# Experts in passes of 192 rows with a packed 64-row tail, and expert 0 prepared one stage earlier

### Which function is being tuned?

```python
def clamped_swiglu(h):
    x_glu, x_lin = h[..., ::2], h[..., 1::2]
    x_glu = jnp.minimum(x_glu, SWIGLU_LIMIT)
    x_lin = jnp.clip(x_lin, -SWIGLU_LIMIT, SWIGLU_LIMIT)
    return x_glu * jax.nn.sigmoid(SWIGLU_ALPHA * x_glu) * (x_lin + 1.0)
...
    logits = xt @ w_router + b_router
    top_vals, top_idx = lax.top_k(logits, TOP_K)            # 4 of 32
    gates = jax.nn.softmax(top_vals.astype(jnp.float32), axis=-1)
...
    def expert_block(args):
        toks, e = args
        hdn = xt[toks] @ w1[e] + b1[e]                      # 1024 -> 2048
        return clamped_swiglu(hdn) @ w2[e] + b2[e]          # 1024 -> 1024
```

### What was edited?

- A pass takes up to 192 rows: a block of 128 and a tail of 64. The number of passes of an expert is its rows over 192, rounded up. The condition for the second block stays "more than 128 rows left".
- The tail's 64 rounded rows and their 64 rests lie side by side in one stationary operand of 128 columns. Each k-tile of the tail then takes two matmuls (weights rounded, weights' rest) instead of three, and the two halves of the PSUM rows are added afterwards: ScalarE copies the lower half out, VectorE adds it into `h_tail`, and the output is added the same way.
- A PSUM bank of the hidden layer is given back after the instruction that reads it last (`bank`), and no longer after the gating is finished (`act`).
- The second set of row transposes of a pass stands at k = 6 of the first hidden chunk, before at k = 4. The rows' buffer is also given back at k = 6.
- Expert 0's first six weight pieces are loaded in the cross stage, and pass 0 is always expert 0's. Its rows are gathered there too, once the table is written.
- The plan row is formed by four transposes on TensorE and one copy, without DRAM.
- Several tensors move to a common layout (`Ahead`), without a change to the work on them.

```diff
-PASS = 256
-REGION = 1024
-MAX_PASSES = NE + SEQ * TOPK // PASS
+TAIL = 64
+PASS = P + TAIL
+REGION = -(-SEQ // PASS) * PASS
+MAX_PASSES = NE + SEQ * TOPK // PASS + 1
...
+ROWS = (P, TAIL)
+PIECES = [("w1", 0, 0), ("w1", 0, 1), ("w1", 1, 0), ("w1", 1, 1), ("w1", 2, 0), ("w1", 2, 1), ("w2", 0, 0),
+          ("w1", 3, 0), ("w1", 3, 1), ("w2", 1, 0), ("w2", 2, 0), ("w2", 3, 0)]
...
+def piece_of(a, e, q):
+    kind, c, half = PIECES[q]
+    if kind == "w1":
+        src = a["w1"][0].rearrange("e (k p) f -> e p k f", p=P)[bass.ds(e, 1), :, 4 * half:4 * half + 4, FW * c:FW * c + FW]
+        return src.rearrange("a p k f -> (a p) k f")
+    return a["w2"][0].rearrange("e (c k p) d -> e p c k d", k=GK, p=P)[bass.ds(e, 1), :, c, :, :].rearrange("a p k d -> (a p) k d")
+def slots_at(scratch, first_slot, b):
+    return scratch["slot_table"][bass.ds(first_slot + P * b, ROWS[b]), :]
+def gather_rows(pool, ahead, scratch, b):
+    return pool.indirect_dma_start(ahead.got[0:ROWS[b], b, :], None, scratch["rows"],
+                                   bass.IndirectOffsetOnAxis(ap=ahead.idx[0:ROWS[b], b, 0:1], axis=0),
+                                   bounds_check=SEQ - 1, oob_is_err=False)
...
+            sp.wait_ge(s["p"], len(groups))
+            for q in range(AHEAD):
+                sp.dma_start(whole(PIECES[q], ahead.raw[q][:, :]), piece_of(a, 0, q)).then_inc(s["ahead"], 16)
             sp.wait_ge(s["bias_parts"], 5)
             sp.dma_start(scratch["bias_parts"].rearrange("e q j n -> (e q) (j n)"), bias_parts[:, :, :].rearrange("p j n -> p (j n)")).then_inc(s["parts_out"], 16)
             for t in range(NT):
...
-            sp.wait_ge(s["plan"], 4)
-            sp.dma_start(scratch["plan"], plan[0:MAX_PASSES + 1, :]).then_inc(s["plan_out"], 16)
-            sp.wait_ge(s["plan_out"], 16)
-            sp.dma_start(plan_row[0:1, :], scratch["plan"].rearrange("(a p) c -> a (p c)", a=1)).then_inc(s["plan_in"], 16)
-            sp.wait_ge(s["plan_in"], 16)
+            sp.wait_ge(s["ahead"], 16 * AHEAD)
...
+            pool.wait_ge(s["p"], len(groups))
+            pool.memset(ahead.got[:, :, :], 0.0).then_inc(s["got_clear"], 1)
             enter(NT - 1)
             pool.wait_ge(s["table"], 16 * NT * TOPK)
+            for b in range(2):
+                pool.dma_start(ahead.idx[0:ROWS[b], b, :], slots_at(scratch, 0, b)).then_inc(s["idx"], 16)
+            pool.wait_ge(s["idx"], 32)
+            pool.wait_ge(s["got_clear"], 1)
+            for i in range(2):
+                pool.wait_ge(s[f"rows_out{i}"], 16 * HT)
+            for b in range(2):
+                gather_rows(pool, ahead, scratch, b).then_inc(s["got"], 16)
+            pool.wait_ge(s["got"], 32)
...
+            pe.wait_ge(s["plan"], 1)
+            pe.wait_ge(s["rT"], 2 * NT)
+            for c in range(4):
+                m = pe.transpose(ps[0][0:1, P * c:P * c + P], pv[:, c:c + 1], ident[:, :])
+            m.then_inc(s["plan_ps"], 1)
...
             col = lambda i: pv[:, i:i + 1]
-            total, expert, first, count, nth, rem, base = (col(i) for i in range(7))
+            expert, base, two, total, first, count, nth, rem = (col(i) for i in range(8))
             dve.wait_ge(s["carry"], NT)
-            then(dve.tensor_scalar(c_up, carry[:, :], float(PASS - 1), None, ALU.add))
-            then(dve.tensor_copy(pi[:, :], c_up))
-            then(dve.tensor_scalar(pi[:, :], pi[:, :], int(math.log2(PASS)), None, ALU.logical_shift_right))
-            then(dve.tensor_copy(n_pass, pi[:, :]))
+            then(dve.tensor_scalar(n_pass, carry[:, :], 0.0, None, ALU.is_gt))
+            then(dve.tensor_scalar(n_pass[:, 0:1], n_pass[:, 0:1], 1.0, None, ALU.max))
+            for k in range(1, REGION // PASS):
+                then(dve.scalar_tensor_tensor(n_pass, carry[:, :], float(k * PASS), n_pass, ALU.is_gt, ALU.add))
             then(dve.tensor_tensor_scan(n_cum, ones_e[:, :], n_pass, 0.0, ALU.mult, ALU.add))
...
+            then(dve.tensor_scalar(two, rem, float(P), None, ALU.is_gt))
+            dve.tensor_copy(total, n_cum[:, NE - 1:NE]).then_inc(s["plan"], 1)
+            dve.wait_ge(s["plan_ps"], 1)
+            dve.tensor_copy(plan_row[0:1, :].rearrange("a (p c) -> a c p", c=4),
+                            ps[0][0:1, :].rearrange("a (c p) -> a c p", c=4)[:, :, 0:MAX_PASSES + 1]).then_inc(s["plan_row"], 1)
...
+        uT = sb("uT3", [P, 2, KD, P], F32R)
+        uT_tail = sb("uT_tail", [P, KD, 2 * TAIL], F32R)
+        sig = sb("sig", [P, 4, FW // 2])
+        rest_half = sb("rest_half", [TAIL, FW])
+        h_tail = sb("h_tail", [TAIL, FW])
         lin = sb("lin", [P, 2, 2, FW // 2])
-        actT = sb("actT", [P, 2, 2, 2, GK, P], F32R)
+        actT = sb("actT", [P, 2, 2, GK, P], F32R)
+        actT_tail = sb("actT_tail", [P, 2, GK, 2 * TAIL], F32R)
...
-            e = plan_of(sp, 0, 0, NE - 1)
-            for q in range(AHEAD):
-                if q == 2:
-                    sp.wait_ge(s["got"], 32)
-                load(e, q)
...
         def _(pool):
+            pool.memset(ones3[:, :, :], 0.0).then_inc(s["cleared"], 1)
+            pool.memset(bias3[:, :], 0.0).then_inc(s["cleared"], 1)
             pool.memset(spare[:, :], 0.0).then_inc(s["cleared"], 1)
-            pool.memset(got[:, :, :], 0.0).then_inc(s["cleared"], 1)
-            pool.wait_ge(s["cleared"], 2)
+            pool.wait_ge(s["cleared"], 3)
+            pool.memset(ones3[0:3, 0, :], 1.0).then_inc(s["cleared"], 1)
+            pool.memset(ones3[0:3, 1, 0:TAIL], 1.0).then_inc(s["cleared"], 1)
+            pool.memset(lin[:, :, :, :], 0.0).then_inc(s["cleared"], 1)
+            pool.memset(y[:, :, :], 0.0).then_inc(s["cleared"], 1)
...
+            def gather_next(i):
+                first_slot = plan_of(pool, i + 1, 1, NE * REGION - PASS)
                 if not is_first(i):
                     pool.wait_ge(s["got"], 32 * i)
-                with nc.allow_non_contiguous_dma("256 row numbers"):
-                    pool.dma_start(idx[:, :, :], slots_at(first_slot)).then_inc(s["idx"], 16)
-                pool.wait_ge(s["idx"], 16 * i + 16)
+                for b in range(2):
+                    pool.dma_start(idx[0:ROWS[b], b, :], slots_at(scratch, first_slot, b)).then_inc(s["idx"], 16)
+                pool.wait_ge(s["idx"], 32 * i + 32)
+                pool.wait_ge(s["got_used"], i + 1)
                 if not is_first(i):
-                    pool.wait_ge(s["got_used"], i)
-                    pool.wait_ge(s["met"], 2 * i - 1)
+                    pool.wait_ge(s["met"], 2 * i)
                 met()
                 for b in range(2):
-                    gather_of(b)
+                    gather_rows(pool, ahead, scratch, b).then_inc(s["got"], 16)
...
+                for b in range(2):
+                    pool.dma_start(out_idx[0:ROWS[b], b, :], slots_at(scratch, first_slot, b)).then_inc(s["out_idx"], 16)
+                pool.wait_ge(s["out_idx"], 32 * i + 32)
...
-            gather(0)
-            pool.memset(ones3[:, :], 0.0).then_inc(s["cleared"], 1)
-            pool.memset(bias3[:, :], 0.0).then_inc(s["cleared"], 1)
-            pool.wait_ge(s["cleared"], 4)
-            pool.memset(ones3[0:3, :], 1.0).then_inc(s["cleared"], 1)
-            pool.memset(y[:, :, :], 0.0).then_inc(s["cleared"], 1)
...
+            def packed_product(ps, lhsT, rhs, start):
+                pe.matmul(ps, lhsT, rhs[0], start=start, stop=False)
+                return pe.matmul(ps, lhsT, rhs[1], start=False, stop=False)
...
                     if nb == 2 and c:
-                        pe.wait_ge(s["act"], 8 * i + (2 * c + b - 1))
+                        pe.wait_ge(s["bank"], 8 * i + (2 * c + b - 1))
                     elif nb == 1 and c >= 2:
-                        pe.wait_ge(s["act"], 8 * i + 2 * (c - 1))
+                        pe.wait_ge(s["bank"], 8 * i + 2 * (c - 1))
                     for k in range(KD):
                         if b == 0 and k % 4 == 0:
                             pe.wait_ge(s["lo"], NPIECE * i + (place("w1", c, k // 4) + 1))
                         hi, lo = parts_of("w1", c, k // 4)
-                        if c == 0 and b == 0 and nb == 2 and k == 4:
+                        if c == 0 and b == 0 and nb == 2 and k == 6:
                             row_transposes(i, 1, 1)
-                        m = product(bank[:, :], [uT[:, j, b, k, :] for j in range(2)], [hi[:, k % 4, :], lo[:, k % 4, :]], k == 0)
+                        w = [hi[:, k % 4, :], lo[:, k % 4, :]]
+                        if b == 0:
+                            m = product(bank[:, :], [uT[:, j, k, :] for j in range(2)], w, k == 0)
+                        else:
+                            m = packed_product(bank[:, :], uT_tail[:, k, :], w, k == 0)
                         if b == nb - 1 and k % 4 == 3:
                             m.then_inc(s["used"], 1)
-                        if c == 0 and b == 0 and k == 4:
+                        if c == 0 and b == 0 and k == 6:
```

(154 more changed lines are left out.)

54 lines of the change are left out of this document (13 added, 41 removed).

### What did one profiled run look like?

The page is one execution under the profiler, slowest core; times in us unless marked ns, Lnnn a source line. Parts: engine busy times, 40 slices in busy tenths (PEclk is TensorE's granted clock), DMA queues, the critical chain, the costliest instruction groups (busy, mean ns, idle before and its releaser), DMA issues. The chain is left out here.

```text
span 2670.8 us, 32115 instructions
## 1 busy us (share of the span) xinstructions
PE 2351.5 (88%) x10430; PEld 1827.3 (68%) x10553; DVE 1690.3 (63%) x1931; ACT 1185.4 (44%) x1461; POOL 440.1 (16%) x438
## 2 busy tenths in 40 slices
PE   5899979979855899999999999999999999999960
PEld 4666667767744677777777777777677777777750
DVE  3167617633644595755896556999857667755568
ACT  3133433232313373543664334767635445534343
POOL 1000013310231111200221000233202111200015
PEclk9999999979976999999999999999999999999985
DMA  4400030041117595755996555999857667755558
GB/s 107 79 24 24 24 110 29 1 140 45 76 48 268 180 356 171 280 179 175 347 353 241 179 175 191 368 357 352 325 179 278 225 239 266 280 175 185 177 185 349
DMA packets 248182, 516.92 MB, mean 194 GB/s; under 512 B 39641, under 2 KB 59794, under 8 KB 247104
## 3 DMA queue, kind: packets, MB, share of 16 engines
q1 hardware_dynamic: 218626, 481.01, 51.4%
q0 software_dynamic: 21904, 34.48, 3.9%
q10 hardware_dynamic: 7598, 0.71, 0.3%
HBM read 501.68 MB, written 48.60 MB: 206 GB/s over the span
## 5 line engine op out<-in xcount | busy, mean ns | idle before, releaser
L2030 DVE TENSOR_TENSOR w_rest<-raw_piece,w_rounded 128x2048 fp32r<-128x2048 f32 x390 | 878.8, 2290 | 153.8 <-ACT w_rounded L1957 153.6
L1957 ACT ACTIVATE w_rounded<-raw_piece 128x2048 fp32r<-128x2048 f32 x390 | 727.9, 1914 | 119.0 <-issue 82.8
L1843 PE MATMUL ex_h<-w_rounded,uT 128*128 128x512 f32 x1440 | 603.5, 419 | 6.8 <-issue 6.8
L1844 PE MATMUL ex_h<-w_rest,uT 128*128 128x512 f32 x1440 | 578.4, 402 | 0.0
L1845 PE MATMUL ex_h<-w_rounded,uT 128*128 128x512 f32 x1440 | 576.7, 400 | 0.0
L1967 ACT ACTIVATE sig<-ex_h 128x256 f32<-128x256 f32 x180 | 69.3, 385 | 603.7 <-remote 342.1
L1843 PEld LDWEIGHTS ex_h<-w_rounded,uT 128*128 128x128 f32 x1440 | 277.8, 193 | 67.3 <-issue 7.1
L1845 PEld LDWEIGHTS ex_h<-w_rounded,uT 128*128 128x128 f32 x1440 | 276.0, 192 | 67.5
L1844 PEld LDWEIGHTS ex_h<-w_rest,uT 128*128 128x128 f32 x1440 | 276.8, 192 | 62.6
L1843 PE MATMUL ex_y<-w_rounded,actT 128*128 128x512 f32 x720 | 305.9, 425 | 9.3 <-DVE actT L2055 9.3
L1793 POOL TENSOR_TENSOR spare<-spare 128x1 f32<-128x1 f32 x65 | 66.5, 1023 | 1455.7 <-DVE y_rows L2091 1229.4
(11 more groups left out here) (321 smaller groups left out, 3042.0 us busy)
## 6 DMA issues: line engine op xcount, KB each, us to landing
raw_piece<-in_w SPq DMA_DIRECT2D x390, 1024.0 KB, 5.5
expert_rows<-expert_y_dram SPq DMA_DIRECT2D x8, 2048.0 KB, 9.4
w_in_raw<-in_w_in SPq DMA_DIRECT2D x14, 512.0 KB, 3.9
h_dram<-h_rows SPq DMA_DIRECT2D x8, 512.0 KB, 2.6
moe_rows_dram<-moe_rows SPq DMA_DIRECT2D x8, 512.0 KB, 3.0
h_tile<-h_dram SPq DMA_DIRECT2D x8, 512.0 KB, 10.4
out_rows<-result SPq DMA_DIRECT2D x8, 512.0 KB, 8.1
x_rows<-in_x SPq DMA_DIRECT2D x3, 1024.0 KB, 9.4
```

The lines of the kernel that those rows point to most:

```text
L1843: pe.matmul(ps, lhsT[0], rhs[0], start=start, stop=False)
L1844: pe.matmul(ps, lhsT[0], rhs[1], start=False, stop=False)
L1957: act.activation(w_hi[place_ % AHEAD][:, :], raw[place_][:, :], ACT.Copy).then_inc(s["hi"], 1)
L2030: dve.tensor_tensor(w_lo[q][:, :], raw[q][:, :], w_hi[q % AHEAD][:, :].bitcast(F32), ALU.subtract).then_inc(s["lo"], 1)
```

### How long did it take before?

| | before |
|---|---|
| median of 3 runs | 2672.94 us |
| the profiled execution, and its span | 2672.49 us, 2670.8 us |
| busy share of the span: TensorE / VectorE / ScalarE / GpSimd | 88% / 63% / 44% / 16% |
| rounds of a weight piece (12 a pass, 6 more ahead) | 390, so 32 passes |
| hidden-layer matmuls of each of the three kinds (32 a block) | 1440, so 45 blocks |
| MB gathered for a pass of two blocks: two of the 13, the other 11 | 0.90 and 0.85, 0.54 to 0.72 |
| last slot table write of the cross stage issued | 790.02 us |
| GpSimd's first instruction of the expert stage | 800.29 us |
| first expert matmul starts | 830.87 us |
| last scatter of the expert stage issued | 2590.55 us |

### What did the forecast say?

TensorE was taken to bound two-block passes, sharing the bound with weight loads in one-block passes. From 2673 us: -143 matmuls, +75 extra passes, -11 start, -10 transposes, +13 tail's chain gave 2597 us, range 2572 to 2632.

### Did it help?

The kernel now needs 4.8% less time.

The changed kernel takes 2546.47 us (4 runs, 2543.79 to 2549.19), against 2673.40 us before (4 runs, 2668.43 to 2679.29). The ratio is 0.9521, 95% interval 0.9506 to 0.9537: 126.9 us less. The predicted 2597 us, with a range of 2572 to 2632, had the direction right and lay 50 us too high.

What follows compares the result with a forecast made beforehand.

Steps and rivals of the forecast that it cites:

- 13 x 11 = 143 us: Second blocks of the 13 two-block passes: 48 fewer matmuls at 0.23 us, 11 us a pass, all on the path.
- The two extra passes: Two experts of about 219 and 207 rows each take a second pass of 37.6 us: 75 us more.
- The start: First expert matmul, at 830.87 us before, comes 8 to 15 us sooner with rows and weights ready before the barrier; 11 taken.
- The step that failed: Row transposes at k = 6 hide some of the wait for the previous pass's leftovers: perhaps 10 us in all.
- The allowance for the tail's chain: Longer copy, add and gating on ScalarE and VectorE behind the tail's 16 matmuls: 1 us in each of 13 passes, 13 more.
- The forecast's way to a slower kernel: Tail's chain and weight pieces hold TensorE 1.8 us at each of four chunks: about 2675 us; chance of slower 0.04.

### Why was the prediction right in its direction and 50 us too high?

**The main cause.** The kernel is 126.9 us faster because 48 matmuls of 512 columns are gone from each of the 13 passes of two blocks, and TensorE sets the length of these passes. With a third matmul back in every k-tile of the tail the changed kernel took 2695.91 us instead of 2546.47, slower than before the change; passes with a tail grew from 64.07 to 75.23 us. The prediction's 13 x 11 = 143 us for this was right; the traces give 145. A matmul on the packed 64 + 64 rows starts as long after its neighbour as one on 128 rows. The Trainium skill, in "TensorE: Matmul & The Clock Gate", section "Back-to-back issue gap", gives the start-to-start time of an isolated matmul at full clock as N / 2.4 + 2.5 ns for N moving columns, about 216 ns for 512, and about 131 ns for a sustained stream of weight loads and matmuls. The traces here, such a stream, differ from both: they have 233 ns, and the measurement decides.

**The two extra passes.** The prediction read two experts as 219 and 207 rows from the bytes of their gathers, each with a second pass of 37.6 us, so 75 us. That held: the kernel ran 34 passes for 32, and with five empty passes more it took 190.4 us more, 38.1 us each, so 76 us for two.

**The start.** Weights and rows of expert 0 ready before the barrier were to give 11 us; the first expert matmul came at 818.81 us instead of 830.87, 12 us. That is a gain of 20 us less a loss of 8. The expert stage, by GpSimd's first instruction, began at 808.24 us instead of 800.29, since the gather of the first rows now stands ahead of the barrier and the last write to the slot table was issued 3 us later (793.08 us, before 790.02). From there to the first matmul it took 10.6 us instead of 30.6. No run takes the parts of this change (weights, rows, plan without DRAM) apart.

**The step that failed: the transposes moved from k = 4 to k = 6, put at "perhaps 10 us in all".** The move alone, in the kernel before, was worth 31.3 us (2642.58 against 2673.89 us), and undone in the changed kernel it cost 34.7 us. The mechanism, six more matmuls ahead of a wait, was right; the size was wrong in two ways. The matmuls hide 6 x 0.233 = 1.4 us in each of the 12 later passes, 17 us in all, and 2 us in the first (a wait of 5.15 us before, 2.93 after), where 10 us for everything had been allowed; the later waits fell by 19 us in all, 3 of them without the move, as the changed kernel with the transposes put back still waits 36.9 us where the kernel before waits 39.5. And the clock fell behind the wait: after 3.25 to 3.35 us of idling the granted clock was 0.50 to 0.69 over 4 us in 11 of 12 places, with matmuls 0.42 us apart instead of 0.23, which took 1.3 to 1.5 us each time (once 2.8), 17 us in all, and 1.8 us more in the first pass. In the changed kernel the 12 waits are 1.65 to 1.80 us and it fell behind none. So waits and clock gave 40 us, some 37 by the move, where 10 were forecast: 30 of the 50 us by which the prediction was off. The prediction looked at the wait and not at the clock behind it, though a window of this kernel's trace would have shown it. The Trainium skill, in "TensorE: Matmul & The Clock Gate", section "HAM oscillation — how this bites in real kernels", describes matmul bursts with idle gaps between them that send the clock back to half rate. This case agrees: it fell to the 1.2 GHz level behind 11 of 12 waits of 3.25 to 3.35 us, and, with the transposes moved alone, behind 4 of 12 waits of 1.85 to 1.93 us.

**The allowance for the tail's chain.** The prediction added 13 us, 1 us a pass, for copy, add and gating behind a shorter tail. None of it came: the page shows 0.0 us idle of TensorE ahead of the tail's 416 hidden-layer matmuls of either kind. VectorE was busy for 43.5 us of 62 us in a pass with a tail, so it had room. The forecast's way to a slower kernel, TensorE held up for 1.8 us at each of four chunks by this chain and the weight pieces around it, needed just this wait. That the PSUM banks are given back earlier may be part of why it stayed away; no run has the longer chain without it.

**The sum again, in us:** -145 matmuls, +76 passes, -12 start, -19 wait in later passes, -2 in the first, -19 clock, -4 at the start of the second pass, where TensorE waited 6.80 us before and 3.15 after. That is -125, against 126.9 measured. It is rounded in places and doesn't prove each term.

The traces allow a second count, from the first hidden-layer matmul of each pass to that of the next (the last pass isn't in it). The 13 passes of two blocks took 1028 us before and 833 after, 195 less; the passes of one block took 686 us for 18 before and 767 for 20 after, 81 more; with the 12 us of the start that is 126 less. The terms above name 189 of the 195 us; about 6 us, some 0.5 a pass, stay without a cause. Of the 81 us, two passes at 36.6 us (the price of an empty one by the traces; 38.1 by the medians) make 73, and 8 are longer waits for gathered rows (11.2 us against 3.3), a cost that the prediction left out.

The 3 to 4 us at the second pass came and went between the kernels (7.13 us with the transposes moved alone, 7.18 with the third matmul, 3.10 with the transposes put back), and no run isolates its cause.

### What carries over to other kernels?

When blocks of rows are padded to the array's width, pack what splits anyway (rounded values and rests) side by side and count whole matmuls saved against whole passes added; here 624 matmuls gone (145 us) paid for two passes (76 us) almost twice over. Price a wait of TensorE with a window on the granted clock just behind it: here a wait of 3.3 us mostly cost 1.3 to 1.5 us more in slow matmuls. And moving an interruption a few matmuls later, behind work that needs nothing from it, was worth 31 to 35 us here, a quarter of this gain, for an edit of two numbers.

### What did the runs show of the hardware that was not expected?

- The clock can fall behind short waits, and the same wait gives either outcome: of two waits of 1.93 us in one run, one left 1.00 and the other 0.60; of 3.13 and 3.14 us in another, one left 0.50 and the other 1.00. A wait of 2.80 us for gathered rows in the changed kernel left 1.00, one of 2.75 us with the third matmul back left 0.68. Counted over 12 places each: 11 falls behind 3.25 to 3.35 us, 9 behind 3.02 to 3.17 us, 4 behind 1.85 to 1.93 us, none behind 1.65 to 1.80 us, and none behind 24 more of that length in the runs with the third matmul and with five more passes. The last two groups lie closer in their waits than in their falls, and what else decides is open.
- A pass whose gather moves no rows costs 38.1 us, as long as one with 128: its 12 pieces of weights are loaded and its matmuls run all the same.
